# Stick-breaking attention layer on one core: the last pair's second gated half, its split and a gate product moved to later slots

## The chip, the cores and the metric

The kernel runs on one core of a Trainium2 chip. The metric is the device time of one execution in microseconds (us). Before the change the median of 3 runs is 686.34 us (685.85 to 687.11).

## The reference, cut to what matters

One decoder layer (DEPTH is 1, so only mixer 0 runs) on 1024 tokens of width 1024, in float32:

```python
h = rmsnorm(x, norm_g)
q, k, v, gate = split(h @ w_in, 4)          # 16 heads of 64
z = q @ k.T * 64 ** -0.5                    # per head, 1024 x 1024
log_beta = log_sigmoid(z)
log_1m = where(key < query, log_beta - z, 0)
after = reverse cumsum(log_1m) - log_1m
a = where(key < query, exp(log_beta + after), 0)
o = a @ v
y = (o * silu(gate)) @ w_out
out = rmsnorm(x + y, final_g)
```

## The kernel before, in words

**Layout.** A matrix product in full precision is made of three passes over numbers split into a high and a low part (high by high, high by low, low by high). So each operand that TensorE (PE) reads has a high part, written by ScalarE (ACT) or VectorE (DVE), and a low part, which is the original minus the high part, made by DVE or GpSimd (POOL).

**Pairs and slots.** The 16 heads are worked on as 8 pairs (p from 0 to 7). A pair has 16 slots. Slot s computes one block of 128 queries of one head (head s // 8, block s % 8, so its width is 128 times (s % 8 + 1) keys). In a slot, PE makes the scores `z_ps` (L663), then 12 or 24 matmuls of the projection of what the next pair needs (L530; in the last pair only the gate, in slots 0 to 7), then the products with the values `o_ps` (L714) and the transposes `t_ps` (L726) of blocks made some slots earlier. ACT makes two sigmoids of the scores (L892 into `rest`, L894 into `a_g`), DVE runs the scan over `rest` (L1123), POOL multiplies the two (L1263). Each transposed tile in `t_ps` is copied by ACT (L877, high part) and subtracted by DVE (L1096, low part), and only then can PE read it at L714.

**The gated output.** The sum over keys of one half (512 tokens) of a pair goes through `o_ps` to `oT` (L869 on ACT, L1086 on DVE). The product `oT * gate` (L1248, POOL), its high part `o_hi` (L883, ACT) and its low part `o_lo` (L1075, DVE, function `out_lo`) follow, and SP stores both parts to DRAM (L432). The gate itself is a sigmoid on ACT (L859) and a product on DVE (L1068, `gate_product`). During pair p it is the output of pair p - 1 that is gated: half 0 in slots 1 and 2, half 1 in slots 5 and 6. In the last pair half 1 has its product in slot 5, its high part in slot 6 and its low part in slot 8 (`LATE_LO`). The last pair's own gate has its two products in slots 10 and 11 (`LATE_GATES`), and the sigmoid of its second half in slot 8.

**The output projection.** From slot 8 of the last pair PE has no input projection left, and fills the slots with parts of the output projection (L643, `project_out`, seven, three, two, two, four, three, four and three steps of three matmuls in slots 8 to 15). The first three output tiles are accumulated over seven pairs in the bank `proj_ps`, one after the other. When one is complete DVE adds the rows of the input `x` to it, into `w_raw` or `stage` (L1142, in slots 8, 11 and 13, `PARTIAL_SLOTS`), and raises `partial_sum`; the next tile's first matmul waits for that, since it needs the bank. Ahead of the first of them PE waits for ACT to have emptied the same bank of the last gate projection (L802). The rows of `x` for the third tile lie in `stage`, loaded by L472 (`load_xs(2)`).

**SP's queue.** SP issues the transfers in the order of its program, and waits in it. Around the change that order is:

```python
load_xs(1)
slot(PAIRS - 1, 1, 7)                       # wait o_lo, store half 1 of pair 6 (L432, two DMAs)
sp.wait_ge(proj_done, 2 * UNITS0 + 8 * (PAIRS - 1) + 2)
sp.wait_ge(o_stored, 64 * (PAIRS - 1))      # both have landed
for b in range(PAIRS - 1):
    load_o(1, b)                            # L464, two DMAs of 256 KB: high and low part
    if b == 3:
        load_xs(2)                          # L472, also waits for the gate product of slot 10
```

Four tiles of `w_out` and, after the last slot, final_g and rows of `x` follow on the same queue. DVE, ACT and POOL each run their slot's operations in the order of their `slot` functions, so a wait in one of them holds all that stands behind it.

Of the kernel before, what the change touches and what calls it, by code (L numbers as in the profile page):

```python
# [16 lines left out]
ALU = mybir.AluOpType  # L17
# [12 lines left out]
HALF = 512  # L30
# [51 lines left out]
def is_first(p):  # L82
    return isinstance(p, int) and p == 0
# [93 lines left out]
WO_RING = 4  # L177

WO_BY_SLOT = {1: (0,), 2: (1,), 3: (2,), 4: (3,), 5: (4,), 6: (5,), 7: (6,), 9: (7,)}
LATE_LO = 8  # L180

WO_TAIL = {1: (8, 9), 2: (10,), 3: (11,), 4: (12, 13)}
WO_AFTER = (14, 15)
LATE_GATES = {1: 0, 10: 4, 11: 8}

# [5 lines left out]
def stick_breaking_layer(nc, x, norm_g, w_in, w_out, final_g, out):  # L193
# [3 lines left out]
    with ExitStack() as ctx:  # L197
# [545 lines left out]
        def _(act):  # L743
# [91 lines left out]
            def slot(p, par, s):  # L835
                evac = evac_at(p, s)
                if evac:
                    kind, half, h = evac

                    if kind == "g" and (s == 0 or not is_last(p)):  # L840
                        act.wait_ge(qk_split, 4 * p + (4 if s == 0 else 7 + half))
                    elif kind == "v":
                        act.wait_ge(qk_split, 4 * p + 5 + half)
                    elif kind == "q":
                        act.wait_ge(t_done, t_base(p) + STEADY[8 if half else 6][0] + 1)
                    elif is_first(p):
                        act.wait_ge(qk_split, 3 + half)
                    else:
                        act.wait_ge(gate_ready, 2 * p - 1 + half)
                    to_stage(proj_ps, h, half)  # L850
                    if kind in "kq":
                        act.wait_ge(stage_ready, h + 1)
                        heads_hi(kind, 1 - par, half)
                if gate_at(p, s):
                    half, number = gate_at(p, s)

                    act.wait_ge(stage_ready, evac[2] + 1)
                    wait(act, o_gated, number - 1)
                    nc.scalar.activation(gate[:, half * HALF:(half + 1) * HALF], stage[:, half, :],  # L859
                                         ACT.Sigmoid).then_inc(gate_sig, 1)  # L860
                if s % 4 == 1 and av_at(p, s - 1) and (not is_tail(p) or s < 9):

                    _, av, ohh, grp, _ = av_at(p, s - 1)[-1]
                    act.wait_ge(av_done, av_base(p) + av + 1)
                    if ohh == 0:
                        wait(act, o_lo, 2 * p - 1 + grp)
                    rows = slice(HD * ohh, HD * ohh + HD)
                    other = slice(HD - HD * ohh, 2 * HD - HD * ohh)
                    nc.scalar.activation(oT[rows, grp * HALF:(grp + 1) * HALF], o_ps[other, :],  # L869
                                         ACT.Copy).then_inc(o_shift, 1)  # L870

                for t, av, _, grp, j in (units_at(p, s - 1) if s else av_at(p, 0)):
                    rel = max(0, j - GQ * grp)
                    act.wait_ge(t_done, t_base(p) + t + 1)
                    wait(act, av_done, av_base(p) + av - 1)
                    to = aT_pad[:, 0, P:2 * P] if rel == GQ - 1 else aT[:, av % 2, 0, rel * P:HALF]
                    nc.scalar.activation(to, t_ps[t % 2][:, rel * P:HALF], ACT.Copy).then_inc(t_hi, 1)  # L877
                if s in (2, 6) and not is_first(p):
                    half = s // 4
                    act.wait_ge(o_gated, 2 * p - 1 + half)  # L880
                    if not is_tail(p):
                        wait(act, o_stored, 64 * (p - 1) + 32 * half)
                    nc.scalar.activation(split_of(p, half)[0], oT[:, half * HALF:(half + 1) * HALF],  # L883
                                         ACT.Copy).then_inc(o_hi, 1)
                if is_tail(p):
                    return

                hh, i = s // 8, s % 8
                width, grp, first = P * (i + 1), i // GQ, z_offset(i)
                act.wait_ge(z_ready, SLOTS * p + s + 1)  # L890
                wait(act, a_ready, SLOTS * p + s - 1)
                nc.scalar.activation(rest[:, s % 2, S - width:S], z_ps[s % 2][:, first:first + width], ACT.Sigmoid,  # L892
                                     scale=-SCALE).then_inc(rest_ready, 1)
                nc.scalar.activation(a_g[grp][:, i % GQ, 0:width], z_ps[s % 2][:, first:first + width], ACT.Sigmoid,  # L894
                                     scale=SCALE).then_inc(beta_ready, 1)
                if v_t_at(p, s) is not None:
                    t = v_t_at(p, s)
                    v_hi(1 - par, s // 8, t_base(p) + t, t % 2)
                if s % 4 in (1, 2) and not is_last(p):
                    split_hi_w((UNITS0 + 1 + s // 4) % 2, s % 4 - 1, UNITS0 + 4 * p + s // 4 + 1)  # L900
                if is_last(p):
                    for n in WO_BY_SLOT.get(s, ()):
                        wait_wo(act, n)
                        nc.scalar.activation(w_out_of(0, 0)[:, n, :], wo_raw[:, n % WO_RING, :], ACT.Copy
                                             ).then_inc(wo_hi, 1)
# [307 lines left out]
        @block.gpsimd  # L1213
        def _(pool):
            pool.dma_start(g_col[:, :], norm_g).then_inc(g_loaded, 16)

            nc.gpsimd.memset(ident[:, :], 0.0).then_inc(zeros_ready, 1)
            pool.wait_ge(zeros_ready, 1)
            nc.gpsimd.affine_select(out=ident[:, :], in_=ident[:, :], compare_op=ALU.not_equal, fill=1.0, base=0,
                                    pattern=[[-1, P]], channel_multiplier=1).then_inc(consts_ready, 1)  # L1220
            nc.gpsimd.memset(restart[:, 0:S - P], 0)
            pool.wait_ge(consts_ready, 2)
            nc.gpsimd.tensor_copy(restart[:, S - P:S], ident[:, :]).then_inc(restart_ready, 1)

            def lo_w(n, ring, part):
                pool.wait_ge(w_hi, n + 1)
                to = w_split[:, ring, :, 4 * part:4 * part + 4, :]
                nc.gpsimd.tensor_tensor(to[:, 1], w_raw[:, part, :].rearrange("p (b n) -> p b n", b=4),  # L1228
                                        to[:, 0].bitcast(F32), ALU.subtract).then_inc(w_ready, 1)

            for n in range(2 * UNITS0 + 2):
                if n == 0:
                    pool.wait_ge(x_scaled, 6)
                lo_w(n, (n // 2) % 2, n % 2)

            def wo_lo_late(n):

                pool.wait_ge(wo_hi, n + 1)
                wait_values(pool, n)
                wo_lo_part(nc.gpsimd, n)  # L1240

            def slot(p, par, s):
                if s in (1, 5) and not is_first(p):
                    half = s // 4
                    pool.wait_ge(o_summed, 4 * p - 1 + half)
                    pool.wait_ge(gate_ready, 2 * p - 1 + half)
                    cols = slice(half * HALF, (half + 1) * HALF)
                    nc.gpsimd.tensor_tensor(oT[:, cols], oT[:, cols], gate[:, cols], ALU.mult  # L1248
                                            ).then_inc(o_gated, 1)
                if is_tail(p):  # L1250
                    for n in WO_TAIL.get(s, ()):
                        if n < KB + KB // 2:
                            wo_lo_late(n)
                    return

                i = s % 8
                width = P * (i + 1)
                a = a_g[i // GQ][:, i % GQ, 0:width]
                if is_first(p) and s == 0:
                    pool.wait_ge(consts_ready, 2)  # L1260
                pool.wait_ge(beta_ready, SLOTS * p + s + 1)
                pool.wait_ge(scan_done, SLOTS * p + s + 1)
                nc.gpsimd.tensor_tensor(a, a, rest[:, s % 2, S + 1 - width:S + 1], ALU.mult  # L1263
                                        ).then_inc(a_ready, 1)
                if s % 2 and not is_last(p):
                    part = s % 4 // 2
                    lo_w(2 * (UNITS0 + 4 * p + s // 4 + 1) + part, (UNITS0 + 1 + s // 4) % 2, part)

            over_pairs(pool, slot)


            for n in range(KB + KB // 2, 2 * KB):
                wo_lo_late(n)
# [24 lines left out]
```

## Time and profile before

| | us |
|---|---|
| median of 3 runs | 686.34 |
| lowest and highest run | 685.85, 687.11 |
| profiled execution, its own time | 685.96 |
| its span | 684.0 |
| PE busy | 667.7 |
| DVE busy | 476.3 |
| ACT busy | 427.9 |
| POOL busy | 281.3 |

The span is the time from the first to the last instruction in the trace; the execution's own time is 1.96 us longer. PE is busy in 98% of the span. The last pair's slots lie between about 544 and 603 us of the span, and slot 8, where the output projection begins, starts on PE at 569.69 us.

### The profile page before, as it was taken

How to read it: one execution, taken by the hardware profiler on the slowest of the kernel's cores; microseconds unless marked ns; L12 is line 12 of the kernel's file. 1: busy time of each engine (PE TensorE's matmuls, PEld its weight loads, DVE VectorE, ACT ScalarE, POOL GpSimd, SP SyncE). 2: the span in 40 equal slices, each digit the busy share in tenths (PEclk: the TensorE clock that was granted, in tenths of full speed). 3: DMA queues.
4: the chain of work that ended last, by engine and by line, in shares of the span. 5: the costliest groups of instructions: out<-in, count | busy, mean ns of one | idle time of the engine just before them, and what ended most of it. 6: DMA issues, size and time to landing. Idle time of an engine off the chain costs nothing.

```text
span 684.0 us, 10936 instructions
## 1 busy us (share of the span) xinstructions
PE 667.7 (98%) x3450; PEld 563.8 (82%) x3450; DVE 476.3 (70%) x624; ACT 427.9 (63%) x801; POOL 281.3 (41%) x225
## 2 busy tenths in 40 slices
PE   5999999999999999999999999999999999999996
PEld 5787888888888888888888888888888887888885
DVE  5844767776778667766777777867686799755555
ACT  5714757676767676766676767666667785532533
POOL 2232444454454445443636263535363544354000
PEclk9999999999999999999999999999999999999999
DMA  7140311141014101420141113210331156731332
GB/s 292 47 112 27 93 32 31 63 124 33 31 32 137 48 18 32 123 66 27 31 123 61 31 33 109 75 31 19 89 92 46 45 184 224 270 124 46 130 141 100
DMA packets 28123, 57.65 MB, mean 84 GB/s; under 512 B 3376, under 2 KB 3504, under 8 KB 28080
## 3 DMA queue, kind: packets, MB, share of 16 engines
q1 hardware_dynamic: 25168, 50.95, 24.7%
q10 hardware_dynamic: 2880, 6.21, 2.4%
q8 instruction: 16, 0.26, 0.2%
q14 instruction: 27, 0.22, 0.1%
q0 software_dynamic: 32, 0.00, 0.0%
HBM read 37.23 MB, written 11.53 MB: 71 GB/s over the span
## 4 chain that ended last, share of the span: by engine, by line
PE 90%; DVE 5%; ACT 2%; issue 1%; DMA 1%; POOL 1%; ACTq 0%; POOLq 0%; DVEq 0%
PE proj_ps L530 46%; PE o_ps L714 10%; PE z_ps L663 9%; PE t_ps L726 9%; PE z_ps L643 8%; PE proj_ps L643 3%; DVE rest L1123 3%; PE o_ps L530 2%; PE t_ps L544 1%; PE z_ps L563 1%; DMA a_group<-x 1%; DVE hT L982 1%; POOL a_group L1263 1%; PE z_ps L555 1%; ACT rest L892 1%
## 5 line engine op out<-in xcount | busy, mean ns | idle before, releaser
L530 PE MATMUL proj_ps<-hT,w_split 128*128 128x512 f32 x1464 | 361.3, 394 | 1.1 <-ACT stage L802 0.9
L530 PEld LDWEIGHTS proj_ps<-hT,w_split 128*128 128x128 f32 x1464 | 270.1, 188 | 56.5 <-ACT stage L802 1.1
L1263 POOL TENSOR_TENSOR a_group<-a_group,rest 128x128 f32<-128x128 f32 (+7 forms) x128 | 159.0, 1242 | 300.3 <-DVE rest L1123 300.3
L1123 DVE TENSOR_TENSOR_SCAN rest<-rest,restart 128x128 f32<-128x128 f32 (+7 forms) x128 | 207.4, 1621 | 16.1 <-ACT rest L892 15.5
L877 ACT ACTIVATE aT<-t_ps 128x512 fp32r<-128x512 f32 (+2 forms) x160 | 80.1, 532 | 60.3 <-PE t_ps L726 58.8
L1096 DVE TENSOR_TENSOR aT<-t_ps,aT 128x512 fp32r<-128x512 f32 (+2 forms) x160 | 93.1, 607 | 33.2 <-ACT aT L877 31.9
L1228 POOL TENSOR_TENSOR w_split<-w_raw,w_split 128x512 fp32r<-128x512 f32 x64 | 91.4, 1429 | 35.1 <-DVE w_split L948 25.1
L663 PE MATMUL z_ps<-arena 128*128 128x512 f32 (+2 forms) x384 | 96.3, 366 | 0.3 <-DVE arena L1031 0.3
L1031 DVE TENSOR_TENSOR arena<-stage,arena 64x512 fp32r<-64x512 f32 x64 | 44.0, 687 | 67.4 <-ACT arena L822 66.8
L892 ACT ACTIVATE rest<-z_ps 128x128 f32<-128x128 f32 (+7 forms) x128 | 83.8, 655 | 10.4 <-PE z_ps L663 9.1
L894 ACT ACTIVATE a_group<-z_ps 128x128 f32<-128x128 f32 (+7 forms) x128 | 84.4, 659 | 0.0
L726 PE MATMUL t_ps<-ident,a_group 128*128 128x128 f32 x576 | 83.7, 272 | 0.6 <-POOL a_group L1263 0.6
L714 PE MATMUL o_ps<-aT,arena 128*128 128x512 f32 (+2 forms) x320 | 81.0, 359 | 1.0 <-DVE aT L1096 1.0
L726 PEld LDWEIGHTS t_ps<-ident,a_group 128*128 128x128 f32 x576 | 68.9, 140 | 8.5 <-issue 0.9
L802 ACT ACTIVATE stage<-proj_ps 128x512 f32<-128x512 f32 x61 | 36.5, 599 | 58.7 <-PE proj_ps L530 58.7
L714 PEld LDWEIGHTS o_ps<-aT,arena 128*128 128x128 f32 x320 | 59.7, 188 | 14.9 <-DVE aT L1096 2.7
L663 PEld LDWEIGHTS z_ps<-arena 128*128 128x128 f32 x384 | 59.6, 190 | 5.1 <-DVE arena L1031 0.8
L643 PE MATMUL z_ps<-arena,hT 128*128 128x512 f32 (+1 forms) x270 | 60.9, 382 | 0.0
L643 PEld LDWEIGHTS z_ps<-arena,hT 128*128 128x128 f32 x270 | 48.7, 188 | 9.3
L869 ACT ACTIVATE oT<-o_ps 64x512 f32<-64x512 f32 x32 | 19.0, 593 | 58.5 <-PE o_ps L714 58.4
L1086 DVE TENSOR_TENSOR oT<-o_ps,oT 64x512 f32<-64x512 f32 x32 | 22.0, 689 | 25.0 <-ACT oT L869 24.6
L829 ACT ACTIVATE w_split<-w_raw 128x512 fp32r<-128x512 f32 x56 | 35.8, 640 | 0.5
(96 smaller groups left out, 447.5 us busy)
## 6 DMA issues: line engine op xcount, KB each, us to landing
w_raw<-w_in SPq DMA_DIRECT2D x63, 256.0 KB, 2.6
arena<-arena SPq DMA_DIRECT2D x32, 256.0 KB, 4.3
wo_raw<-w_out SPq DMA_DIRECT2D x16, 256.0 KB, 4.0
o_hi_scratch<-o_split SPq DMA_DIRECT2D x14, 256.0 KB, 2.1
o_lo_scratch<-o_split SPq DMA_DIRECT2D x14, 256.0 KB, 2.4
hT<-o_hi_scratch SPq DMA_DIRECT2D x14, 256.0 KB, 5.3
hT<-o_lo_scratch SPq DMA_DIRECT2D x14, 256.0 KB, 6.6
a_group<-x SPq DMA_DIRECT2D x13, 256.0 KB, 3.9
```

The source lines that it names most:

```text
L530: return nc.tensor.matmul(bank[:, :], w_split[:, ring, wl, b, :], hT[:, hl, b, half * HALF:(half + 1) * HALF], start=(b == 0 and n == 0), ...
L643: mm = nc.tensor.matmul(bank[:, cols], hT[:, ol, b, tokens], w_out_of(nh, wl)[:, b, cols], start=(b == first and m == 0), stop=(b == last ...
L663: mm = nc.tensor.matmul(z[:, c0:c1], q, k_of(par, hh, swapped)[:, c0 - first:c1 - first], start=not swapped, stop=swapped)
L714: mm = nc.tensor.matmul(o_ps[:, c:HALF], v_of(apar)[:, j, 2 * ahh:2 * ahh + 2, :] .rearrange("p x d -> p (x d)"), moving, start=(j == 0 an ...
L726: last = nc.tensor.transpose(t_ps[t % 2][:, i2 * P:(i2 + 1) * P], a_g[grp][:, i2, j * P:(j + 1) * P], ident[:, :])
L877: nc.scalar.activation(to, t_ps[t % 2][:, rel * P:HALF], ACT.Copy).then_inc(t_hi, 1)
L892: nc.scalar.activation(rest[:, s % 2, S - width:S], z_ps[s % 2][:, first:first + width], ACT.Sigmoid, scale=-SCALE).then_inc(rest_ready, 1)
L894: nc.scalar.activation(a_g[grp][:, i % GQ, 0:width], z_ps[s % 2][:, first:first + width], ACT.Sigmoid, scale=SCALE).then_inc(beta_ready, 1)
L1096: nc.vector.tensor_tensor(lo, t_ps[t % 2][:, rel * P:HALF], hi.bitcast(F32), ALU.subtract).then_inc(t_lo, 1)
L1123: nc.vector.tensor_tensor_scan(span, span, restart[:, S - 1:(S - 1 - width if width < S else None):-1], 0.0, ALU.mult, ALU.max).then_inc(s ...
L1228: nc.gpsimd.tensor_tensor(to[:, 1], w_raw[:, part, :].rearrange("p (b n) -> p b n", b=4), to[:, 0].bitcast(F32), ALU.subtract).then_inc(w_ ...
L1263: nc.gpsimd.tensor_tensor(a, a, rest[:, s % 2, S + 1 - width:S + 1], ALU.mult).then_inc(a_ready, 1)
```

## The change

In the last pair alone, four things come later. POOL's product of half 1 (L1248) moves from slot 5, ahead of that slot's `a_g` product, to slot 8, behind that slot's. ACT's high part of it (L883) moves from slot 6 to slot 9. DVE's low part (`out_lo`) moves from slot 8 to slot 10. The sigmoid of the last gate's second half (L859) moves from slot 8 to slot 10 on ACT, and its product on DVE from slot 11 to slot 12. The number of operations stays as it was.

```diff
-LATE_LO = 8
+LATE_PRODUCT, LATE_HI, LATE_LO = 8, 9, 10
+LATE_SIGMOID = 10
...
-LATE_GATES = {1: 0, 10: 4, 11: 8}
+LATE_GATES = {1: 0, 10: 4, 12: 8}
...
-                if gate_at(p, s):
-                    half, number = gate_at(p, s)
-
-                    act.wait_ge(stage_ready, evac[2] + 1)
+                gate_slot = {8: None, LATE_SIGMOID: 8}.get(s, s) if is_last(p) else s
+                if gate_slot is not None and gate_at(p, gate_slot):
+                    half, number = gate_at(p, gate_slot)
+
+                    act.wait_ge(stage_ready, evac_at(p, gate_slot)[2] + 1)
                     wait(act, o_gated, number - 1)
...
-                if s in (2, 6) and not is_first(p):
-                    half = s // 4
+                if s in (2, LATE_HI if is_last(p) else 6) and not is_first(p):
+                    half = int(s > 2)
                     act.wait_ge(o_gated, 2 * p - 1 + half)
...
+            def out_product(p, half):
+
+                pool.wait_ge(o_summed, 4 * p - 1 + half)
+                pool.wait_ge(gate_ready, 2 * p - 1 + half)
+                cols = slice(half * HALF, (half + 1) * HALF)
+                nc.gpsimd.tensor_tensor(oT[:, cols], oT[:, cols], gate[:, cols], ALU.mult
+                                        ).then_inc(o_gated, 1)
+
             def slot(p, par, s):
-                if s in (1, 5) and not is_first(p):
-                    half = s // 4
-                    pool.wait_ge(o_summed, 4 * p - 1 + half)
-                    pool.wait_ge(gate_ready, 2 * p - 1 + half)
-                    cols = slice(half * HALF, (half + 1) * HALF)
-                    nc.gpsimd.tensor_tensor(oT[:, cols], oT[:, cols], gate[:, cols], ALU.mult
-                                            ).then_inc(o_gated, 1)
+                if s in (1, 5) and not is_first(p) and not (is_last(p) and s == 5):
+                    out_product(p, s // 4)
...
                 nc.gpsimd.tensor_tensor(a, a, rest[:, s % 2, S + 1 - width:S + 1], ALU.mult
                                         ).then_inc(a_ready, 1)
+                if is_last(p) and s == LATE_PRODUCT:
+                    out_product(p, 1)
```

## Rows read from the trace of the kernel before

**Rows 1.** The page: PE's and its loads' busy time, and the granted clock.

```profile
PE 667.7 (98%) x3450; PEld 563.8 (82%) x3450; DVE 476.3 (70%) x624; ACT 427.9 (63%) x801; POOL 281.3 (41%) x225
PEclk9999999999999999999999999999999999999999
```

**Rows 2.** Waits of PE, 540 to 684 us: total us, times, longest.

```profile
PE o_ps L714 <- DVE aT L1096: 1.0, 2, 0.6
PE t_ps L726 <- POOL a_group L1263: 0.6, 2, 0.3
PE proj_ps L643 <- DVE w_raw L1142: 0.3, 1, 0.3
```

**Rows 3.** Timeline of PE: start, duration (us), line, tiles, count [idle before].

```profile
565.59 0.62 PE L714 MATMUL o_ps<-aT,arena 128*128 128x384 f32 x2 [0.39 <-DVE aT L1096]
566.17 1.17 PE L663 MATMUL z_ps<-arena 128*128 128x512 f32 x4
...
569.32 0.50 PE L714 MATMUL o_ps<-aT,arena 128*128 128x256 f32 x2 [0.59 <-DVE aT L1096]
...
570.48 5.04 PE L643 MATMUL proj_ps<-arena,hT 128*128 128x512 f32 x21
...
576.67 2.36 PE L643 MATMUL proj_ps<-arena,hT 128*128 128x512 f32 x9
...
588.10 3.02 PE L643 MATMUL proj_ps<-arena,hT 128*128 128x512 f32 x12 [0.31 <-DVE w_raw L1142]
...
596.25 2.92 PE L643 MATMUL proj_ps<-arena,hT 128*128 128x512 f32 x12
```

**Rows 4.** Timeline of DVE, slots 5, 8, 10 and 13 of the last pair.

```profile
561.80 2.68 DVE L1123 TENSOR_TENSOR_SCAN rest<-rest,restart 128x768 f32<-128x768 f32 x1
...
575.36 0.66 DVE L1075 TENSOR_TENSOR o_split<-oT,o_split 128x512 fp32r<-128x512 f32 x1
575.94 0.68 DVE L1142 TENSOR_TENSOR w_raw<-proj_ps,w_raw 128x512 f32<-128x512 f32 x1
...
583.12 0.67 DVE L1068 TENSOR_TENSOR gate<-stage,gate 128x512 f32<-128x512 f32 x1
...
593.62 1.76 DVE L1123 TENSOR_TENSOR_SCAN rest<-rest,restart 128x768 f32<-128x768 f32 x1
595.29 0.67 DVE L1142 TENSOR_TENSOR stage<-proj_ps,stage 128x512 f32<-128x512 f32 x1
```

**Rows 5.** Timeline of POOL, slot 5 of the last pair.

```profile
561.58 1.29 POOL L1248 TENSOR_TENSOR oT<-oT,gate 128x512 f32<-128x512 f32 x1
```

**Rows 6.** Timeline of ACT, slots 6, 7 and 8 of the last pair.

```profile
563.42 0.62 ACT L883 ACTIVATE o_split<-oT 128x512 fp32r<-128x512 f32 x1
...
567.38 1.03 ACT L892 ACTIVATE rest<-z_ps 128x1024 f32<-128x1024 f32 x1 [0.54 <-PE z_ps L663]
...
569.73 0.60 ACT L802 ACTIVATE stage<-proj_ps 128x512 f32<-128x512 f32 x1
```

**Rows 7.** Timeline of SP's DMA issues, first and last of both runs of loads.

```profile
555.84 0.34 SPq L464 DMA_DIRECT2D hT<-o_hi_scratch  x1
...
560.17 0.59 SPq L464 DMA_DIRECT2D hT<-o_lo_scratch  x1
...
578.85 0.34 SPq L464 DMA_DIRECT2D hT<-o_hi_scratch  x1
...
583.82 0.33 SPq L472 DMA_DIRECT2D stage<-x  x1
```

**Rows 8.** DMA view, issues at 560.17, 582.26 and 583.82: KB, us to landing.

```profile
hT<-o_lo_scratch SPq DMA_DIRECT2D x1, 256.0 KB, 7.0
...
hT<-o_lo_scratch SPq DMA_DIRECT2D x1, 256.0 KB, 7.2
...
stage<-x SPq DMA_DIRECT2D x1, 256.0 KB, 6.3
```

**Rows 9.** Busy time by window: PE, PEld, DVE, ACT, POOL, clock, DMA share, GB/s.

```profile
585.00:590.00 5.00, 4.69 (x24) 3.79 (x23) 5.00 (x8) 2.83 (x6) 1.39 (x1) 1.00 1.05 389
```

## The prediction

> **What bounds the kernel.** I read the page first: TensorE is busy in 98% of the span, its clock granted in full throughout, while VectorE has 70%, ScalarE 63% and GpSimd 41% [rows 1]. So the time is the sum of the matmuls plus PE's idle time, and a change that adds and removes no matmul can only move idle time. Next the waits of PE from 540 us on [rows 2]: from the last pair to the end they come to 1.9 us, and 1.3 of that is DVE's: 1.0 for the low part of transposed tiles (L1096) and 0.3 for the bank `proj_ps`. The two POOL waits (0.6) stand at slot 0 and behind slot 15, and nothing in the change precedes them on the chain. The timeline then gives the places: 0.39 us at 565.59 and 0.59 us at 569.32, ahead of the value products of slots 6 and 7, and 0.31 us at 588.10 [rows 3]. A fourth is unlisted: 576.67 comes 0.29 us later than eight transposes before it allow (elsewhere eight of them are followed after 0.79 us), and it begins when DVE's sum of 575.94 ends [rows 3, 4]. Everything the change can give back is these: 0.39 + 0.59 + 0.29 + 0.31 = 1.6 us.
>
> **Why DVE is late there.** The scan of slot 5 takes 2.68 us, the scan of the same width in slot 13 takes 1.76 [rows 4]. The first begins at 561.80, in the middle of the product that moves, 561.58 to 562.87 [rows 5]: 1.07 us of overlap, 0.92 us of lengthening. The scan has practically waited for GpSimd. The Trainium skill (SBUF — State Buffer, Who interferes with whom) says that a VectorE instruction with two SBUF inputs and a GpSimd instruction that reads SBUF exclude each other for a whole instruction; the rows agree, 0.92 of 1.07.
>
> **The steps.**
>
> 1. *Product out of slot 5 (POOL).* Scan 5 ends 0.92 us earlier, and what stands behind it on DVE with it; the next scan also meets a little less of GpSimd's own `a_g` product. About 1.0 us, enough for both waits, 0.39 and 0.59 [rows 3]. PE would reach the scores of slot 8 0.98 us earlier.
>
> 2. *High part out of slot 6 (ACT).* 0.62 us less on ACT there [rows 6]. It doesn't all count: the last scores of slot 7 come 0.39 earlier (565.78 in place of 566.17), and ACT's sigmoid starts when they end, at about 566.99 in place of 567.38. From that start to the end of L802 ACT has 2.95 us of work in a row (567.38 to 569.73, plus 0.60) [rows 6], so the bank is free at 569.94, and the first output projection starts 0.15 later as before, at 570.1 in place of 570.48. PE is there at 569.5 and waits 0.6. Of the 0.98 us only 0.38 is left: ACT is late next. The sigmoid of slot 8 lies behind L802 and doesn't help here.
>
> 3. *Slot 8.* DVE no longer has `out_lo` (0.66 us, [rows 4]) ahead of the sum of the first tile. The sum can start when the 21 matmuls end (about 575.2) and is done at 575.9; PE finishes its transposes at 575.99. The 0.29 us is gone: 0.38 + 0.29 = 0.67 earlier.
>
> 4. *What slots 8 to 10 get.* POOL's product (1.29, [rows 5]) now runs at about 575.1 to 576.4, beside DVE work that reads PSUM. ACT's high part starts when it is done and its tile copies are, about 577.0, and delays the sigmoids of slot 9 by some 0.1 us against before. ACT sits idle for 1.9 us before its next tile, so the late sigmoid fits there too. I cost all three at nothing; without that cover the high part's 0.62 and the sigmoid's 0.63 would fall on the tile copies that PE waits for.
>
> 5. *Slots 10 to 12 (DVE).* Low part and gate product now stand together in slot 10, the second one partly blocked by GpSimd, so they end at about 584.4. Slot 11 loses its gate product (0.67, the same operation as at 583.12 [rows 4]), so the sum of the second tile ends about 587.3 and PE starts at 587.3 to 587.4 in place of 588.10: 0.75 earlier in all, with 0.2 of the 0.31 left as a wait. The product in slot 12 lies in 2.2 us of idle DVE.
>
> 6. *What is behind the low part: SP's queue.* This is where I think the change loses. SP waits for the low part, stores both parts, waits for them to land, then issues eight loads of half 1 and behind them the `x` rows of the third tile. Before, the low part ended at 576.02 [rows 4], the first load was issued at 578.85 and the `x` load at 583.82 [rows 7]; it landed 6.3 us later [rows 8], at 590.1. That is 14.1 us from the end of the low part, and it wasn't needed until DVE's sum at 595.29 [rows 4]: 5.2 us of slack. The low part moves from 576.02 to the end of slot 10's scan, 582.45 (582.26 + 0.95 - 0.1 for the pipeline - 0.67), plus 0.66, so 583.1: 7.1 us later. The deadline moves the other way, to 595.29 - 0.75 = 594.54. With the same 14.1 us the rows land at 597.2. DVE waits at its sum in slot 13, done at 597.2 + 0.05 + 0.67 = 597.9, and PE's matmuls of slot 14, which began at 596.25 [rows 3], begin at 597.95: 1.7 us later than before. PE then idles about 2.4 us. The rest of slots 14 and 15, the scores of slot 15 included, starts from PE there, so nothing makes it good.
>
> The 14.1 us has a disputed part. The `x` load was held 0.9 us by the gate product that ended at 583.79 [rows 4]; in the new order nothing holds it. But the load issued ahead of it, at 582.26, landed 7.2 us later [rows 8], at 589.5, so the queue was full and an earlier issue would hardly have landed earlier. The first half shows the same: nine transfers counted from the issue at 555.84, the ninth issued at 560.17 and landed 7.0 later [rows 7, 8], at 567.2, 11.3 us after the first issue; here 590.1 - 578.85 = 11.3 again. Lowest bound: after the first landing (2.9 us from its issue) the other eight at the 389 GB/s of a full window [rows 9], 8 x 0.262 MB / 389 = 5.4 us, so 8.3 in place of 11.3 and a landing at 594.2, just in time. I take 11.3, measured twice, and keep 8.3 for the range. The four `w_out` tiles and the other loads of half 1 come 7 us later as well; the first reader of those is past 602 us and they land by 604, the tiles' reader past 608.
>
> **Sum.** 685.96 (the profiled execution's own time) + 1.7 = 687.7 us. The median of the runs shown is 0.4 above that execution and their spread is 685.85 to 687.11; I leave the number on the profile.
>
> **Rivals.**
>
> *A, the `x` rows come in time.* The queue drains at 389 GB/s, since no store has just been written beside the loads, or DRAM answers better at that time. Then only steps 1 to 5 count: 686.0 - 0.75 = 685.2. For it: 389 GB/s stands in the trace with the same kind of loads [rows 9]. Against it: two runs of nine transfers both took 11.3. It decides from 594.5 us on: each microsecond of later landing costs one. The Trainium skill (DMA: Bandwidth & Descriptors, Specifications) gives about 358 GB/s of HBM per core as the limit; an estimate from it is 5.9 us for the eight, a landing at 594.7 and a time of 685.4. The trace disagrees in both directions: 389 in a window, 11.3 us over the nine.
>
> *B, in between.* The missing hold of 0.9 us does pull the landing forward, or the low part is done at 582.5. Landing at 595.2 to 596.8: 685.7 to 687.3.
>
> *C, the scan wasn't held by GpSimd.* Then steps 1 and 2 give nothing and only 0.3 to 0.6 is gained from 3 and 5, the low part ends about 0.4 later, and the time is some 688.2. Against it: rows 4 and 5.
>
> *D, the stalls go without ACT being late.* Step 2's wait doesn't appear and the landing is early: up to 1.6 gained, 684.4.
>
> **How the numbers follow.** Forecast, landing after 596.8: 0.48. A 0.16, B 0.24, C 0.07, D 0.05. A measurement of this kernel can tell about 0.2%, 1.4 us, from no change. The forecast's 1.7 lies just over that, so I count a few hundredths of it as same, and C as slower: slower 0.52, same 0.42 (A, B and that part), faster 0.06 (D and a little of A). Range: from A, 685.2, to C with the landing 0.7 later, 688.9.
>
> **What the profile would show.** Right: scan 5 at 1.8 us; no wait at the value products of slots 6 and 7; a wait of PE of 0.6 for L802 at slot 8; the `x` load of the third tile issued near 590, landing near 597; DVE idle on that DMA in slot 13 and PE idle some 2 us for L1142. Wrong: the sum in slot 13 without a DMA wait (A), PE's value products of slots 6 and 7 still waiting (C), or a PE wait behind the moved high part in slots 9 and 10 (step 4).

## The result, and the profile after

The changed kernel takes 688.59 us (median of 8 runs, 687.00 to 689.82) against 686.17 for the kernel before (8 runs, 685.79 to 687.11): a ratio of 1.0033, 95% interval 1.0024 to 1.0042, so 1.6 to 2.9 us longer. The forecast was 687.7: 1.7 over the profiled execution before, 1.5 over this median. The profiled execution takes 688.18 us with a span of 686.1, 2.1 more than before.

The page first. PE has 1.2 us more of busy time for the same 3450 matmuls. The clock row, in slices of 17 us, differs only in the last slice, where the kernel ends; from slot 15's scores to the end both executions take 84.5 us, so nothing is lost there.

```profile
PE 668.9 (97%) x3450; PEld 564.6 (82%) x3450; DVE 476.4 (69%) x624; ACT 427.7 (62%) x801; POOL 281.0 (41%) x225
PEclk9999999999999999999999999999999999999998
```

More busy time for the same matmuls is a hint that something besides a wait happened, and the clock row is too coarse to tell what. PE's waits from 540 us on, in the changed kernel (total us, times, longest):

```profile
PE proj_ps L644 <- DVE stage L1144: 1.9, 1, 1.9
PE t_ps L727 <- POOL a_group L1268: 0.5, 2, 0.3
PE proj_ps L644 <- ACT stage L803: 0.3, 1, 0.3
PE o_ps L715 <- DVE aT L1098: 0.3, 1, 0.3
```

Against [rows 2], DVE's 1.0 for the transposed tiles is down to 0.3, the 0.3 for `w_raw` is gone, 0.3 for ACT is new (L803 is the old L802), and 1.9 for `stage` is new: that is the sum of the third tile. PE's timeline gives the places, as [rows 3] did:

```profile
567.94 0.51 PE L715 MATMUL o_ps<-aT,arena 128*128 128x256 f32 x2 [0.32 <-DVE aT L1098]
...
569.37 5.03 PE L644 MATMUL proj_ps<-arena,hT 128*128 128x512 f32 x21 [0.35 <-ACT stage L803]
...
575.26 2.30 PE L644 MATMUL proj_ps<-arena,hT 128*128 128x512 f32 x9
...
586.42 3.03 PE L644 MATMUL proj_ps<-arena,hT 128*128 128x512 f32 x12
...
593.67 1.06 PE L664 MATMUL z_ps<-arena 128*128 128x512 f32 x4
596.67 4.61 PE L644 MATMUL proj_ps<-arena,hT 128*128 128x512 f32 x12 [1.95 <-DVE stage L1144]
601.12 0.52 PE L715 MATMUL o_ps<-aT,arena 128*128 128x384 f32 x2
```

This execution reached the last pair earlier for reasons outside the change: slot 0's gate projection begins at 543.61 in place of 544.07. So I count every position from there; a gain or loss below is the difference of these distances to those of the kernel before. The scores of slot 14 begin 50.06 after it in place of 51.27 (595.34 before): 1.21 gained. The matmuls behind the wait begin at 53.06 in place of 52.18: 0.88 lost. And then the surprise: these twelve matmuls take 4.61 us in place of 2.92 [rows 3], another 1.69 lost. 0.88 + 1.69 - 0.46 of earlier start = 2.1, which is the span's difference.

On DVE (columns as in [rows 4]; L1077 is the low part, L1070 the gate product, L1144 the sum of a tile):

```profile
561.35 1.75 DVE L1125 TENSOR_TENSOR_SCAN rest<-rest,restart 128x768 f32<-128x768 f32 x1
...
581.65 0.67 DVE L1077 TENSOR_TENSOR o_split<-oT,o_split 128x512 fp32r<-128x512 f32 x1
582.24 1.35 DVE L1070 TENSOR_TENSOR gate<-stage,gate 128x512 f32<-128x512 f32 x1
...
595.93 0.69 DVE L1144 TENSOR_TENSOR stage<-proj_ps,stage 128x512 f32<-128x512 f32 x1 [2.23 <-DMA stage<-x]
```

The scan of slot 5 is at 1.75 us, from 2.68. The sum in slot 13 waits 2.23 us for a DMA. SP issued it here, with the time to its landing from the DMA view:

```profile
585.15 0.34 SPq L465 DMA_DIRECT2D hT<-o_hi_scratch  x1
...
588.98 0.60 SPq L473 DMA_DIRECT2D stage<-x  x1
```

```profile
stage<-x SPq DMA_DIRECT2D x1, 256.0 KB, 6.9
```

The low part ends at 582.32 (581.65 + 0.67) and the rows land at 595.9, 13.6 us later. Last, busy time by window (columns as in [rows 9]: the clock is the number ahead of the DMA share):

```profile
594.00:596.00 2.00, 0.73 (x4) 0.36 (x2) 0.07 (x1) 1.68 (x3) 1.39 (x1) 1.00 1.06 404
596.00:597.00 1.00, 0.33 (x1) 0.30 (x2) 1.00 (x2) 0.49 (x1) 0.00 (x0) 1.00 1.06 406
597.00:598.00 1.00, 1.00 (x4) 0.79 (x3) 1.00 (x2) 0.00 (x0) 0.00 (x0) 0.51 1.06 406
...
600.00:601.00 1.00, 1.00 (x5) 0.81 (x4) 0.00 (x0) 0.00 (x0) 0.93 (x1) 0.79 0.98 358
601.00:602.00 1.00, 1.00 (x8) 0.88 (x7) 0.00 (x0) 0.11 (x1) 0.00 (x0) 1.00 0.17 61
```

PE idles from 594.7 to 596.7, and from 597 on its granted clock is 0.5, the lower of its two levels (1.2 in place of 2.4 GHz), until some way into the window that begins at 600. But look at the last column too: the loads run at about 400 GB/s through the very same stretch. Whether idling or the loads slow the matmuls is the first thing to test.

### The profile page after: what moved, and what is told of

It reads as the page before. It is cut to its first block, busy times and chain, and to the rows that moved or that the text cites. A ratio compares the mean times of both kernels' runs of the same rounds, so it can differ in the third digit from the quotient of the medians.

```text
span 686.1 us, 10936 instructions
## 1 busy us (share of the span) xinstructions
PE 668.9 (97%) x3450; PEld 564.6 (82%) x3450; DVE 476.4 (69%) x624; ACT 427.7 (62%) x801; POOL 281.0 (41%) x225
## 4 chain that ended last, share of the span: by engine, by line
PE 91%; DVE 3%; ACT 2%; DMA 2%; issue 1%; POOL 1%; ACTq 0%; POOLq 0%; DVEq 0%
PE proj_ps L531 46%; PE o_ps L715 10%; PE z_ps L664 9%; PE t_ps L727 9%; PE z_ps L644 8%; PE proj_ps L644 4%; PE o_ps L531 2%; PE t_ps L545 1%; DVE rest L1125 1%; DMA stage<-x 1%; PE z_ps L564 1%; DMA a_group<-x 1%; DVE hT L984 1%; ACT rest L894 1%; POOL a_group L1268 1%
## 5 line engine op out<-in xcount | busy, mean ns | idle before, releaser
L803 ACT ACTIVATE stage<-proj_ps 128x512 f32<-128x512 f32 x61 | 36.5, 599 | 58.5 <-PE proj_ps L531 58.5
```

## The experiments

All ran against the kernel before on the same chip: E1 to E4 together (before 686.55, 33 runs), E5 to E8 together (686.42, 25 runs), E9 alone (686.13, 12 runs). The position is the start of slot 14's twelve matmuls of the output projection, counted from slot 0's gate projection, minus 52.18 of the kernel before (596.25 - 544.07), in the profiled execution.

| | median us | ratio (95% interval) | position |
|---|---|---|---|
| the changed kernel | 688.59 | 1.0033 (1.0024 to 1.0042) | +0.88 |
| E8, the same again | 689.20 | 1.0043 (1.0030 to 1.0057) | +1.62 |
| E1, x rows in the stores' gap | 685.59 | 0.9986 (0.9977 to 0.9995) | -1.15 |
| E2, x rows one block earlier | 686.07 | 0.9992 (0.9983 to 1.0001) | -0.82 |
| E3, PE's wait filled | 687.57 | 1.0019 (1.0010 to 1.0028) | +1.36 |
| E4, the gates alone | 685.95 | 0.9993 (0.9984 to 1.0002) | -0.61 |
| E5, the product cut short | 685.46 | 0.9988 (0.9979 to 0.9997) | -0.93 |
| E6, E1 and ACT's copy later | 684.63 | 0.9976 (0.9966 to 0.9986) | -1.75 |
| E7, low part in slot 9 | 685.15 | 0.9981 (0.9972 to 0.9990) | -1.59 |
| E9, E6 and E7 together | 684.54 | 0.9971 (0.9961 to 0.9982) | -2.12 |

### E1: the x rows ahead of the loads

```diff
             slot(PAIRS - 1, 1, 7)
+            load_xs(2)
             sp.wait_ge(proj_done, 2 * UNITS0 + 8 * (PAIRS - 1) + 2)
...
                 load_o(1, b)
-                if b == 3:
-                    load_xs(2)
```

> The changed kernel, with the third tile's x rows issued between the stores of half 1 and the wait for them to land, ahead of all loads. Theory (SP's queue is what the change loses by, everything else gains 1.2 us): the x rows land near 586, DVE's sum in slot 13 waits for nothing, PE's 1.95 us wait in slot 14 is gone and the clock stays at 1.0 there, 685.0 against 686.2 of the kernel before. Rival (the late stage is something else than the x rows, the other late loads for instance): PE still waits 1 us or more in slots 14 to 16 and the time stays over 687.

Measured 0.9986, about 1.0 us less than the kernel before, where the changed kernel is 2.3 over it. The load is issued at 584.70 and takes 2.6 us, so it lands at 587.3, where 586 was expected. PE's timeline in slot 14:

```profile
594.78 1.07 PE L663 MATMUL z_ps<-arena 128*128 128x512 f32 x4
595.70 2.92 PE L643 MATMUL proj_ps<-arena,hT 128*128 128x512 f32 x12
```

No wait, 2.92 us, granted clock 1.00. Everything else of the change stays, the first load of half 1 is issued 2.84 us behind the low part (2.83 in the changed kernel), and the sum is a gain. One transfer of 256 KB, issued behind eight others, turned a kernel 0.14% faster into one 0.33% slower.

### E2: one block fewer ahead of it

```diff
-                if b == 3:
+                if b == 2:
                     load_xs(2)
```

> The changed kernel, with the x rows issued behind six loads of half 1 in place of eight. Theory (the landing follows the bytes ahead of it in the queue): landing 1.3 to 1.6 us earlier, near 594.4, PE idle in slot 14 for 0.4 us and not 1.95; 685.5 if the clock holds, 687 if a shorter idle time lowers it too. Rival (the landing is set by the moment, not by the queue): same landing, 688.6.

The rows land 5.7 us after their issue at 589.59, so at 595.3, 11.7 after the end of the low part (583.58) in place of 13.6 to 14.2. DVE waits 0.48 for them and PE a little:

```profile
596.18 3.02 PE L644 MATMUL proj_ps<-arena,hT 128*128 128x512 f32 x12 [0.20 <-DVE stage L1144]
```

With six loads in front in place of eight the landing comes 1.9 to 2.5 us sooner, as it should if it follows the bytes in front; the rival, a fixed moment, is out. PE's loss against E1 is 0.33 (-0.82 against -1.15), near the 0.4 expected, and the clock stays full after so short a wait. The time's interval reaches 1.0001: alone it doesn't show a gain, the position of one profiled execution does.

### E3: is it the idling or the loads?

```diff
+                if is_last(p) and s == 14:
+                    pe.wait_ge(beta_ready, SLOTS * p + 14)
+                    for _ in range(18):
+                        nc.tensor.transpose(z_ps[1][:, 0:P], ident[:, :], ident[:, :])
                 if isinstance(p, int):
                     for _ in range(EARLY_BY_SLOT.get((p, s), 0)):
```

> The changed kernel, with 18 transposes of the identity into an unused part of the scores' buffer in slot 14, where PE waits. They are extra work that nothing reads. Theory (idle time lowers PE's clock, 1.7 us on top of the wait): PE busy through the wait, granted clock 1.0 after it, the twelve matmuls of slot 14 in 2.9 us and not 4.6, 686.9 in place of 688.6. Rival (the loads that run at 390 to 406 GB/s just then slow the matmuls): they take 4.6 us as before, 688.6.

PE's timeline, and busy time by window behind the wait:

```profile
595.30 2.13 PE L700 MATMUL z_ps<-ident 128*128 128x128 f32 x18
597.93 3.02 PE L644 MATMUL proj_ps<-arena,hT 128*128 128x512 f32 x12 [0.51 <-DVE stage L1148]
```

```profile
598.00:601.00 3.00, 3.00 (x14) 2.50 (x15) 2.27 (x2) 0.00 (x0) 0.59 (x1) 1.00 1.05 399
```

The rows land at 597.05 here, later than in the profiled execution of the changed kernel (595.9), so the position is worse, +1.36, and the time is 1.3 us over the kernel before where 0.7 was expected. Yet the twelve matmuls take 3.02 us with the loads at 399 GB/s, at a granted clock of 1.00. The rival falls: the loads don't slow the matmuls. Idle time did. In time the kernel with the extra work stands at 1.0019, against 1.0033 and 1.0043 (E8) without it; the first two intervals overlap, so the rows carry the verdict and the time only agrees. The table holds a second sign: turn each ratio into microseconds and take the position off. The rest is 1.4 us in the changed kernel and 1.3 in E8, whose clock falls, and between -0.1 and 0.3 in all eight others. The sentence of the Trainium skill that bears on it (TensorE: Matmul & The Clock Gate, What's actually happening) is that a clock gate sets the array's clock by how busy PE has been, full when busy and half when idle; the rows agree: 0.51 after the idle stretch, 1.00 where it was filled.

### E4: the gates alone

On the kernel before, only the sigmoid (slot 8 to 10) and the gate product (slot 11 to 12):

```diff
+LATE_SIGMOID = 10
...
-LATE_GATES = {1: 0, 10: 4, 11: 8}
+LATE_GATES = {1: 0, 10: 4, 12: 8}
...
+                gate_slot = {8: None, LATE_SIGMOID: 8}.get(s, s) if is_last(p) else s
...
```

> The kernel before, with only the last gate moved: its sigmoid in slot 10, its product in slot 12. Theory (step 5 alone): PE's wait of 0.31 us at 588.10 gone, nothing else, 685.9 against 686.2. Rival (the sigmoid's place in slot 8 counts as well, by ACT's tile copies): 685.5 or less.

PE's waits from 540 us on:

```profile
PE o_ps L715 <- DVE aT L1098: 1.0, 2, 0.6
PE t_ps L727 <- POOL a_group L1265: 0.6, 2, 0.3
```

Only the listed 0.3 has gone, as expected, but the position is 0.61 better: up to slot 11 it stands within 0.03 of the kernel before and gains it all at the matmuls of slot 12 (0.49) and of slot 13 (0.62). So the listed wait of 0.31 stood for a stall of 0.6; matmul ends are modelled, and part of a stall hides under the last scores' bar. The sigmoid's place in slot 8 costs nothing. The time's interval, 0.9984 to 1.0002, holds both 0.3 and 0.6.

### E5: the product cut short, nothing moved

```diff
                     cols = slice(half * HALF, (half + 1) * HALF)
+                    if is_last(p) and s == 5:
+                        cols = slice(HALF, HALF + 16)
```

> The kernel before, with the product of slot 5 in the last pair cut to 16 of its 512 columns (496 columns of one gated half are left without their gate). Nothing moves. Theory (steps 1 to 3: the product holds the scan, and ACT is late next): scan 5 at 1.75 us, PE's two waits of 0.4 and 0.6 us shrink to one of 0.3 or less, a wait for ACT of 0.1 to 0.6 appears at slot 8, since the high part is still in slot 6, and the time is 0.4 to 0.7 below the kernel before. Rival C of the prediction (the scan is long for another reason): 2.68 us and 686.5.

```profile
562.09 1.75 DVE L1123 TENSOR_TENSOR_SCAN rest<-rest,restart 128x768 f32<-128x768 f32 x1
```

PE's waits from 540 us on:

```profile
PE proj_ps L643 <- ACT stage L802: 0.4, 1, 0.4
PE proj_ps L643 <- DVE w_raw L1142: 0.3, 1, 0.3
PE o_ps L714 <- DVE aT L1096: 0.3, 1, 0.3
```

Scan 5 falls from 2.68 to 1.75 us with the product short and all else in place: the product held it, rival C is out. The position is 0.93 better, more than the 0.4 to 0.7 expected; the time is 0.12% less, 0.8 us, and its interval holds both. ACT's wait at slot 8 appears although the high part is still in slot 6, so step 2's move of it did nothing for PE: in this kernel and in the changed one, slot 8's output projection starts 0.65 earlier than before, no more.

The same holds one slot later. Here the low part is still in slot 8, ahead of the first tile's sum, and PE's matmuls of slot 9 are:

```profile
576.03 2.36 PE L643 MATMUL proj_ps<-arena,hT 128*128 128x512 f32 x9
```

Counted from slot 0 (544.37 here) that is 31.66, against 32.60 in the kernel before and 31.65 in the changed one: 0.94 gained with the low part in place, 0.95 with it moved. So the product's leaving slot 5 gives all that is gained up to slot 9.

### E6: ACT's copy behind the evacuation

E1 and one more edit, in ACT's slot function; tile 6 of `w_out` is copied at the end of slot 8:

```diff
-                    for n in WO_BY_SLOT.get(s, ()):
+                    for n in {7: (), 8: (6,)}.get(s, WO_BY_SLOT.get(s, ())):
```

> The changed kernel with the x rows in the stores' gap, and with ACT's high part of w_out tile 6 moved from the end of slot 7 to the end of slot 8, behind the emptying of the gate's bank that PE waits for. Theory (ACT's 0.35 us at slot 8 is on the path): that wait is gone, 0.3 below e1_x_in_store_gap, a ratio of 0.9982 to the kernel before. Rival (DVE's low part of that tile, waiting for ACT in slot 7, holds the scan of slot 8 and with it the first tile's sum): same as e1 or slower.

All waits of PE from 540 us on:

```profile
PE t_ps L726 <- POOL a_group L1267: 0.6, 2, 0.3
PE o_ps L714 <- DVE aT L1097: 0.3, 1, 0.3
```

ACT's wait is gone. Against E1 0.5 is gained at slot 8 itself and 0.6 at slot 14 (listed: 0.35), and the ratio is 0.9976 for 0.9982 expected. The expected value lies inside the interval, which also overlaps E1's: the gain over E1 is shown by the position and the wait that is gone. The rival, DVE held by the later copy, doesn't show: the scan of slot 8 takes 2.02 us in both.

### E7: the low part in slot 9

```diff
-LATE_PRODUCT, LATE_HI, LATE_LO = 8, 9, 10
+LATE_PRODUCT, LATE_HI, LATE_LO = 8, 9, 9
```

> The changed kernel with the low part in slot 9 in place of slot 10, SP's order as in the changed kernel. Theory (the landing is a fixed 13.6 us behind the end of the low part): low part ends about 3.6 us earlier, at 578.8, the x rows land at 592.4 to 593, ahead of the 593.7 at which DVE wants them, no wait in slot 14, clock 1.0, 685.0 to 685.6. Rival (the landing is bound by something at 590 to 596 us): PE waits again, 687 or more.

```profile
579.38 0.67 DVE L1077 TENSOR_TENSOR o_split<-oT,o_split 128x512 fp32r<-128x512 f32 x1
...
583.25 0.67 DVE L1070 TENSOR_TENSOR gate<-stage,gate 128x512 f32<-128x512 f32 x1
...
594.99 0.69 DVE L1144 TENSOR_TENSOR stage<-proj_ps,stage 128x512 f32<-128x512 f32 x1
```

No wait and 0.9981, but by a hair. Counted from slot 0 (545.21 here, 544.03 in E8) the low part ends 3.9 us earlier than in E8, more than the 3.6 expected. But the rows, issued at 587.65, land 7.2 later, at 594.85, 14.8 us behind the low part's end at 580.05, and the sum begins at 594.99. My 13.6, taken from one profile, was at the short end. An unexpected gain stands beside it: 1.59 against E1's 1.15. In slot 10 the gate product no longer stands behind the low part and beside GpSimd's product: 0.67 us in place of the 1.35 in the changed kernel. The second tile's sum is free earlier for slot 12.

### E8: the changed kernel again

> The changed kernel once more, unaltered, for one comparison with the three others on the same chip. Theory: 2.3 us over the kernel before, the wait of 1.5 to 2.5 us in slot 14 and the granted clock near 0.5 for some 3 us after it; a run in which the clock holds would be 1.7 us shorter.

```profile
597.83 4.53 PE L644 MATMUL proj_ps<-arena,hT 128*128 128x512 f32 x12 [2.62 <-DVE stage L1144]
```

```profile
597.00:601.00 4.00, 3.17 (x8) 2.51 (x9) 3.09 (x3) 0.00 (x0) 0.69 (x1) 0.58 1.05 393
```

The low part ends at 582.79, the rows land at 597.0, 14.2 later; the wait is 2.62 and the clock falls again, 4.53 us for the twelve. 1.0043, 3.0 us: above the 2.3 expected, by the longer wait. Its interval overlaps the first. In none of the five runs did the clock hold: its mean over a whole run is 0.995 to 0.997. In one of the eight runs of the first comparison it was 0.999, and that run took 687.00 us; the seven others had 0.995 to 0.997 and took 688.41 to 689.82. That agrees with the price of 1.7, though a mean over a whole run is a coarse sign: the kernel before has 0.997 to 1.0.

### E9: all three edits

> The changed kernel with all three edits that helped: the x rows in the stores' gap, ACT's high part of tile 6 behind slot 8's evacuation, the low part in slot 9. Theory (they remove different idle times of PE: the 2.1 us of slot 14 with its clock, the 0.5 at slot 8, the 0.3 to 0.4 at slot 12): slot 14 begins 2.1 us earlier on PE than in the kernel before, counted from slot 0, against 1.75 in e6 and 1.6 in e7; ratio 0.9969. Rival (SP, which now waits for the gate product of slot 10 before it may load, makes the loads of half 1 late, or DVE in slot 9 holds slot 10's copies): no better than e6, 0.9976.

```profile
PE t_ps L726 <- POOL a_group L1267: 0.6, 2, 0.3
PE o_ps L714 <- DVE aT L1097: 0.3, 1, 0.3
```

The position is -2.12, as worked out beforehand, and 0.9971: 2.0 us less than the kernel before, and faster than both kernels clear of the interval. Of all waits from 540 us on, the 0.3 at slot 7 and the two for GpSimd are left. Its interval overlaps that of E6, so that the low part's place adds to E6 is shown by the position (-2.12 against -1.75), not by the time.

## Why the prediction was right, and where it wasn't

The sign, the place and the cause of the wait were right: SP's queue behind the moved low part. The size was right partly by luck, as the last paragraphs of this section work out. By its steps:

**Step 1 and rival C.** Right: 2.68 to 1.75 us. The gain was mis-sized in detail: I took the listed waits, 0.39 and 0.59, and expected none to be left. Removing the first was worth 0.64 at slot 6's transposes. Of the second 0.32 is left: scan 6 takes 2.62 us, where a scan of that width beside no product takes 2.01 (slot 14), since GpSimd's own product runs beside it. In all 0.92 is gained at slot 8's scores.

**Step 2.** Right in kind: ACT's L802 is late next, 0.35 listed for 0.6 forecast. Of the 0.92 there remain 0.65, I said 0.38. The sequence of ACT's work came as stated, but its start, tied to slot 7's scores, was 0.64 earlier and not 0.39. The high part's own move was worth nothing (E5).

**Step 3.** 0.29 forecast, 0.30 measured, from 0.65 to 0.95: the right number for the wrong reason. E5 gets the same with the low part still in slot 8. With the scans 0.9 us earlier the first tile's sum was in time anyway; moving `out_lo` gave PE nothing. **Step 4.** No PE wait in slots 9 and 10: the cost of nothing held.

**Step 5.** Mis-sized: 0.1 net forecast at slot 12, 0.25 measured, and 0.6 when done alone (E4). The 0.35 us between is the low part's and gate product's crowding in slot 10, which step 5 named but not as a loss: with the low part in slot 9 the position is 0.44 better than E1's (E7). Steps 1 to 5 together: 0.75 forecast, 1.21 measured, 1.15 in E8. The prediction's ceiling for what can be given back, 1.6 us, was too low as well, since it added up listed waits: E9 is 2.12 better.

**Step 6.** Landing 14.1 behind the low part: measured 13.6, 14.2 (E8), 14.0 (E3), 14.8 (E7). The nine transfers, from first issue to last landing, took 10.7 us in the profiled execution, 10.9 in E8, 11.1 in E3 and 12.0 in E7, so 11.3 was the right base; the bound of 8.3 from the full window's rate never came, and rival A, for which it was the condition, would have needed it. Rival B's case, a landing somewhat earlier than forecast, is there too: counted from slot 0 as in the kernel before, the rows land at 596.4 in the profiled execution, inside B's 595.2 to 596.8, and at 597.0 in E8, beyond it. PE behind the wait: 1.7 forecast, 0.88 and 1.62 measured. The low part's end was forecast at 583.1 and is at 582.8, in E8 and, counted from slot 0, in the first profile too.

**What is missing.** No step has the clock. I let PE idle "about 2.4 us" and charged it only the wait. Behind it twelve matmuls took 1.7 us more (1.6 in E8), which E3 gives to the idle stretch. With that price the forecast would have been 1.7 + 1.7 = 3.4 over before. In the profiled execution the wait cost 0.88 and the clock 1.69, 2.6 together. So the forecast's 1.7 came near the measured 2.3 because two errors went opposite ways: PE's start behind the wait was put 0.8 us too late, since the low part ended 0.3 earlier than forecast and the rows landed 13.6 and not 14.1 us behind it, and the clock had no price. In E8 the wait's 1.62 is near the forecast, and what is missing, 1.6, is the clock (together 3.2, by the ratio 3.0). The larger gain of steps 1 to 5 reaches this place only through those 0.3 us of the low part: PE's start behind the wait is set by the landing.

Open: why the landing varies between 13.6 and 14.8 us behind the low part. Part of it is seen in SP's own issues. In E7 the third load's issue takes 1.51 us in place of 0.43, and the rows are issued 7.6 us behind the low part in place of 6.7; in E8 the second store's takes 1.01. What holds them isn't shown.

## What to carry to other kernels

When a step is moved later, follow what its engine's stores release: a load far down a queue may keep its length and lose its slack, and one that is needed first belongs ahead of the bulk, best in the gap in which the queue waits for its own stores. On a PE-bound kernel price a stall of microseconds at more than its length, since the matmuls behind it may run at half clock: 1.95 us of listed waiting cost 1.7 more here, while single ones of 0.2 and 0.5 us left the clock full. A listed wait in front of matmuls can understate what its removal gives, as it did three times here. And before a gain is put down to one of several moves, make one of them alone: two of these moves, the high part's and the low part's, had to follow the product but gave PE nothing of their own.

## What the runs showed that I had not expected

- PE idle for 1.95 us, and for 2.62 in E8, with full work before: granted clock 0.5 for over 3 us afterwards. Idle for 0.20 (E2) and 0.51 (E3): clock 1.00.
- Loads into SBUF at 399 GB/s leave the time of twelve matmuls as it is: 3.02 us (E3), and 2.92 in E1 with 387 to 406 GB/s beside them.
- A DVE product with both inputs in SBUF took 1.35 us, from 582.24, beside a GpSimd product that ran from 581.88 to 583.04; begun 0.2 us ahead of the GpSimd product, it took 0.67 (E7, 583.25 and 583.47).
- Listed waits of 0.39, 0.31 and 0.35 us were worth 0.64, 0.6 and 0.5 us in position when removed.
